# A decoder layer's projection stage: a third gate buffer, the convolution's last steps between the memory steps, and RMSNorm weights spread by TensorE

**Profiler page.** One profiled execution on the slowest core, in us unless ns is written; L12 is line 12 of the kernel. 1 busy time (PEld: TensorE's weight loads), 2 busy tenths in 40 slices (PEclk: granted clock), 3 DMA queues, 4 the chain that ended last, 5 costly groups with the idle time before them and its releaser, 6 DMA issues.

```text
span 1660.9 us, 32925 instructions; the slowest of 8 cores (1651.1 to 1660.9 us)
## 1 busy us (share of the span) xinstructions
PE 1595.3 (96%) x10968; PEld 966.3 (58%) x10968; DVE 755.0 (45%) x1815; ACT 936.8 (56%) x1863; POOL 64.9 (4%) x101
## 2 busy tenths in 40 slices
PE   3899799999999999999999999999999999999997
PEld 2466685446566666666665656565565655655443
DVE  4379996622343434344434433343343434343443
ACT  4534234562577777777777768665654644632432
POOL 1011100002000000000000000000000000101000
PEclk9999999999999999999999999999999999999999
DMA  9999972667414142415151506154261552639542
GB/s 252 235 190 193 194 155 51 140 188 193 102 58 97 58 91 70 95 59 103 58 115 39 142 19 151 26 137 89 65 146 33 134 98 62 135 70 196 179 141 88
DMA packets 51855, 192.96 MB, mean 116 GB/s; under 512 B 8048, under 2 KB 12784, under 8 KB 44144
## 3 DMA queue, kind: packets, MB, share of 16 engines
q0 software_dynamic: 13792, 65.54, 24.9%
q1 hardware_dynamic: 33456, 121.12, 23.0%
q10 hardware_dynamic: 4448, 4.19, 0.8%
HBM read 243.79 MB, written 12.58 MB: 154 GB/s over the span
## 4 chain that ended last, share of the span: by engine, by line
PE 77%; DVE 11%; DMA 6%; issue 3%; ACT 2%; DVEq 0%; POOL 0%; SPq 0%; ACTq 0%; POOLq 0%
PE pm L1064 25%; PE pm L1050 24%; DVE acc L806 9%; PE pO L1098 8%; PE pS L1085 7%; PE pm L1116 6%; PE pmm L677 5%; DMA xp<-x_all 2%; DMA xb<-x_halo 2%; DMA wv<-w_out 2%; DMA xb<-x_own 1%; DVE hb L818 1%; ACT P L1176 0%; ACT xp L262 0%; PE pmm L680 0%
## 5 line engine op out<-in xcount | busy, mean ns | idle before, releaser
L1050 PE MATMUL pm<-wv,xT 128*128 128x384 bf16 (+1 forms) x3072 | 515.6, 310 | 0.0
L1064 PE MATMUL pm<-xT,wk 128*128 128x512 bf16 x2048 | 505.9, 379 | 0.0
L1173 ACT ACTIVATE P<-pS,bdg,rstd 128x128 bf16<-128x128 f32 x512 | 233.0, 456 | 289.2 <-PE pS L1085 204.7
L1050 PEld LDWEIGHTS pm<-wv,xT 128*128 128x128 bf16 x3072 | 285.4, 98 | 117.1
L1064 PEld LDWEIGHTS pm<-xT,wk 128*128 128x128 bf16 x2048 | 184.5, 98 | 148.5
L1176 ACT ACTIVATE P<-pS,bnd,rstd 128x384 bf16<-128x384 f32 (+2 forms) x448 | 264.1, 590 | 0.0
L1098 PEld LDWEIGHTS pO<-V,P 128*128 128x128 bf16 x2304 | 189.3, 98 | 121.9 <-issue 7.1
L1098 PE MATMUL pO<-V,P 128*128 128x129 bf16 x2304 | 256.9, 221 | 1.3 <-DVE P L1271 1.0
L1085 PE MATMUL pS<-qT,KT 128*128 128x384 bf16 (+3 forms) x768 | 250.3, 326 | 3.6 <-ACT P L1176 2.8
L1179 ACT ACTIVATE P<-pS,bnd,rstd 128x384 bf16<-128x384 f32 (+2 forms) x256 | 169.8, 671 | 90.8 <-PE pS L1085 80.8
L1210 DVE CAST KT<-pm 128x512 bf16<-128x512 f32 x128 | 88.4, 691 | 234.2 <-PE pm L1064 234.0
(11 more groups left out here) (136 smaller groups left out, 867.8 us busy)
## 6 DMA issues: line engine op xcount, KB each, us to landing
xp<-x_all SPq DMA_DIRECT2D x128, 512.0 KB, 4.7
xT<-x_t POOLq DMA_DIRECT2D x32, 1024.0 KB, 13.3
wb<-w_pack POOLq DMA_DIRECT2D x44, 512.0 KB, 14.7
xp<-w_in SPq DMA_DIRECT2D x32, 512.0 KB, 5.6
xb<-x_own SPq DMA_DIRECT2D x8, 1024.0 KB, 14.5
xo<-x_own SPq DMA_DIRECT2D x8, 1024.0 KB, 6.1
out<-obuf SPq DMA_DIRECT2D x16, 512.0 KB, 2.7
wv<-w_out POOLq DMA_DIRECT2D x8, 512.0 KB, 20.2
```

The source lines that it names most:

```text
L1050: inst = e.matmul(out=pm[gi % 2][:, 0:w], lhsT=x_[:, k, i * 128:(i + 1) * 128], rhs=wv[:, k, c0:c0 + w], start=(k == 0), stop=(k == 15))
L1064: inst = e.matmul(out=pm[gi % 2][:], lhsT=wk[:, k, h * 128:(h + 1) * 128], rhs=x_[:, k, :], start=(k == 0), stop=(k == 15))
L1173: inst = e.activation(out=P[t % NPB][:, 0:128], in_=pS[t % 2][:, 0:128], func=AF.Exp, bias=bdg[c % 2][:, kt, h:h + 1], scale=r_)
```

**Starting point.**

- time, median of 2 runs: 1662.94 us (1662.68 to 1663.19)
- profiled execution, its time: 1662.78 us
- its span, slowest core (all cores): 1660.9 us (1651.1 to 1660.9)
- TensorE busy, share of the span: 1595.3 us, 96%
- VectorE, ScalarE busy: 755.0 us (45%), 936.8 us (56%)
- chain that ended last: TensorE, VectorE, DMA: 77%, 11%, 6%
- first V matmul of the second stage on the chain: 374.27 us
- VectorE's wait for the RMSNorm weights, at the start: 13.8 us
- weights load norm_g_rep, mem_norm_g_rep: 1024 KB each, 14.1 and 22.5 us to landing

**Computes.**

```python
h = rmsnorm(x, norm_g[l])                      # x: 8192 x 2048, f32
proj = h @ w_in[l]
(cv_a, cv_b, cv_gate, fq, fk, fv, f_logit, fox_gate, mq, mem_gate) = jnp.split(proj, SPLITS, axis=-1)

u = cv_a * jax.nn.sigmoid(cv_b)                # conv group, 512 channels
u = causal_depthwise_conv(u, conv_w[l], conv_b[l])        # 31 taps
u = jax.nn.silu(layernorm(u, conv_ln_g[l], conv_ln_b[l]))
y_conv = (u @ w_conv_pw[l]) * jax.nn.silu(cv_gate)

logf = jax.nn.log_sigmoid(f_logit + b_f[l])
y_fox = fox_attention(fq, fk, fv, logf) * jax.nn.silu(fox_gate)   # 8 heads, causal, forget bias

mk, mv = jnp.split(rmsnorm(mem, mem_norm_g[l]) @ w_mem_kv[l], 2, axis=-1)
y_mem = memory_attention(mq, mk, mv) * jax.nn.silu(mem_gate)      # 4 heads into 256 memory tokens

x = x + jnp.concatenate([y_conv, y_fox, y_mem], axis=-1) @ w_out[l]
return rmsnorm(x, final_g)
```

**Change tried.** The RMSNorm weights arrive as one row of 8 KB each; TensorE multiplies a one-row tile of ones with that row, 512 columns at a time, and VectorE copies the eight results from PSUM. A third gate buffer lies where the layernorm's mean comes later; the gate groups are moved in the order of the groups, the first to the front. The last 14 convolution steps stand two by two behind the first seven memory steps, the sums over channels and the layernorm four steps later than before. The transposes of the memory output stand two by two behind four of the "g" projections, and the folding of the K weights ("FK") is spread anew.

```diff
--- before.py
+++ after.py
@@ -31,4 +31,4 @@
 
-WGROUPS = [("b", 0), ("a", 0), ("b", 1), ("a", 1), ("mq", 0), ("mk", 0), ("mq", 1), ("mk", 1), ("fg", 0), ("mv", 0), ("fg", 1), ("mv", 1),
-           ("fg", 2), ("fg", 3), ("mg", 0), ("mg", 1), ("q", 0), ("q", 1), ("q", 2), ("q", 3), ("g", 0), ("g", 1)]
+WGROUPS = [("b", 0), ("a", 0), ("b", 1), ("a", 1), ("fg", 0), ("mq", 0), ("mk", 0), ("mq", 1), ("mk", 1), ("mv", 0), ("fg", 1), ("mv", 1),
+           ("mg", 0), ("fg", 2), ("mg", 1), ("fg", 3), ("q", 0), ("q", 1), ("q", 2), ("q", 3), ("g", 0), ("g", 1)]
 MOVING = ("fg", "mg", "mv")
@@ -285,2 +285,4 @@
             mg_rep = at("mgrep_1", [128, D], F32, A_WK + 20480)
+
+            grow = [at("grow_1", [128, D], F32, A_XP), at("mgrow_1", [128, D], F32, A_V + 8256)]
             hb = [at(f"hb_{i}", [128, D], BF16, A_X1 + 4096 * i) for i in range(4)]
@@ -291,3 +293,3 @@
             hTh = at("hTh_1", [128, 16, 256], BF16, A_V)
-            gfs = [at(f"gfs_{i}", [128, NJ, GW], BF16, A_V + 4096 * i) for i in range(2)]
+            gfs = [at(f"gfs_{i}", [128, NJ, GW], BF16, (A_V, A_V + 4096, A_WK + 28672)[i]) for i in range(3)]
             ymem = at("ymem_1", [128, NJ, 512], BF16, A_V)
@@ -321,3 +323,4 @@
             d_wb = [[sem(f"d_wb{i}{h}") for h in range(2)] for i in range(6)]
-            d_gsp = [sem("d_gsp0"), sem("d_gsp1")]
+            d_gsp = [sem("d_gsp0"), sem("d_gsp1"), sem("d_gsp2")]
+            GB = (0, 1, 0, 2)
             d_ycs, d_yms, d_wfst = sem("d_ycs"), sem("d_yms"), sem("d_wfst")
@@ -328,2 +331,3 @@
             s_u2, s_mvone = sem("s_u2"), sem("s_mvone")
+            s_gbm, s_gbe = sem("s_gbm"), sem("s_gbe")
             s_ms, s_mex, s_mpv, s_mrec, s_ym = sem("s_ms"), sem("s_mex"), sem("s_mpv"), sem("s_mrec"), sem("s_ym")
@@ -415,3 +419,3 @@
                         fv += 1
-            oslots += [("T", 10), ("T", 11), ("CV", 22, 124)]
+            oslots += [("T", 10), ("T", 11), ("CV", 22, 110)]
             for wi in range(4, 16):
@@ -420,3 +424,3 @@
                 put_group(wi)
-                behind = {"mq": (0, 1, 2, 3), "fg": (1, 4, 7) if wi == 8 else (2, 5), "mg": (2, 5)}.get(kind, ())
+                behind = {"mq": (0, 1, 2, 3), "fg": (1, 4, 7) if wi == 4 else (2, 5), "mg": (2, 5)}.get(kind, ())
                 tail = oslots[n0:]
@@ -440,14 +444,14 @@
                     oslots.append(("MS", r // 2 + 1))
-                if r == 4:
-                    oslots.append(("LS",))
-                if r in (5, 7):
-                    for qc in range(2):
-                        put("lm" if r == 5 else "lq", None, 0, qc)
-                if r in (9, 11):
-                    oslots.append(("SR", (r - 9) // 2))
-                if r == 8:
+                if r < 7:
+                    oslots.append(("CV", 110 + 2 * r, 112 + 2 * r))
+                if r == 6:
                     oslots.append(("RS",))
+                if r == 8:
+                    oslots += [("LA",), ("LS",)]
+                if r in (9, 11):
+                    for qc in range(2):
+                        put("lm" if r == 9 else "lq", None, 0, qc)
+                if r in (13, 14):
+                    oslots.append(("SR", r - 13))
                 if r >= 12:
-                    oslots.append(("U", r - 12))
-                if r >= 10:
                     oslots.append(("FK", fk))
@@ -455,4 +459,4 @@
             for i in range(8):
-                if i == 1:
-                    for j in range(NJ):
+                if 1 <= i < 5:
+                    for j in (2 * i - 2, 2 * i - 1):
                         put("ymt", None, j, 0)
@@ -462,6 +466,8 @@
                 if i < 4:
-                    oslots.append(("US", i))
+                    oslots.append(("U", i))
+                if 1 <= i < 5:
+                    oslots.append(("US", i - 1))
             for i in range(8):
                 put("pw", None, i // 2, i % 2)
-                if i in (3, 7):
+                if i % 2 == 1:
                     oslots.append(("FK", fk))
@@ -529,8 +535,7 @@
                     if t == 0:
+                        e.dma_start(out=grow[0][0:1, :], in_=g_rep_d[0:1, :]).then_inc(d_grep, 16)
+                        e.dma_start(out=grow[1][0:1, :], in_=mg_rep_d[0:1, :]).then_inc(d_mg, 16)
+                    if t == 1:
                         e.dma_start(out=ident[:], in_=ident_d).then_inc(d_ident, 16)
                     e.dma_start(out=xb[t % 4][:], in_=tile_src(t)).then_inc(d_xb[t % 4], 16)
-                    if t == 0:
-                        e.dma_start(out=g_rep[:], in_=g_rep_d).then_inc(d_grep, 16)
-                    if t == 7:
-                        e.dma_start(out=mg_rep[:], in_=mg_rep_d).then_inc(d_mg, 16)
                 e.dma_start(out=convw[:], in_=convw_d).then_inc(d_convw, 16)
@@ -583,2 +588,9 @@
             def p2_tensor(e):
+                e.wait_ge(s_cst, 1)
+                for b in range(2):
+                    e.wait_ge((d_grep, d_mg)[b], 16)
+                    for n in range(4):
+                        if b == 1:
+                            e.wait_ge(s_gbe, n + 1)
+                        e.matmul(out=pmo[n][:], lhsT=ones_f[0:1, :], rhs=grow[b][0:1, n * 512:(n + 1) * 512], start=True, stop=True).then_inc(s_gbm, 1)
                 for slot in oslots:
@@ -638,2 +650,4 @@
                             e.wait_ge(*ev_of[mi - 4])
+                        elif mi == 0:
+                            e.wait_ge(s_gbe, 8)
                         if kind == "b" and qc < 2:
@@ -744,3 +758,3 @@
                             e.wait_ge(s_ym, 32)
-                            e.wait_ge(s_lv, 12)
+                        e.wait_ge(s_lv, 6 + 2 * ct)
                         e.activation(out=u2T[:, ct, :], in_=acc[:, ct, :], func=AF.Silu, bias=convp[:, 2, ct:ct + 1],
@@ -770,5 +784,5 @@
                         elif kind == "fg":
-                            if gi >= 2 and t == 0:
-                                e.wait_ge(d_gsp[gi % 2], 16)
-                            inst = e.activation(out=gfs[gi % 2][:, t, :], in_=pm_[:, 0:GW], func=AF.Silu)
+                            if gi == 2 and t == 0:
+                                e.wait_ge(d_gsp[0], 16)
+                            inst = e.activation(out=gfs[GB[gi]][:, t, :], in_=pm_[:, 0:GW], func=AF.Silu)
                         elif kind == "mg":
@@ -780,3 +794,3 @@
                             e.wait_ge(*ev_of[mi])
-                            e.dma_start(out=gscr[:, :, gi * GW:(gi + 1) * GW].rearrange("j p c -> p j c"), in_=gfs[gi % 2][:]).then_inc(d_gsp[gi % 2], 16)
+                            e.dma_start(out=gscr[:, :, gi * GW:(gi + 1) * GW].rearrange("j p c -> p j c"), in_=gfs[GB[gi]][:]).then_inc(d_gsp[GB[gi]], 16)
                         if kind == "ymt" and t == NJ - 1:
@@ -792,3 +806,6 @@
                 e.memset(mv[:], 1.0).then_inc(s_mvone, 1)
-                e.wait_ge(d_grep, 16)
+                for b in range(2):
+                    for n in range(4):
+                        e.wait_ge(s_gbm, 4 * b + n + 1)
+                        e.tensor_copy(out=(g_rep, mg_rep)[b][:, n * 512:(n + 1) * 512], in_=pmo[n][:]).then_inc(s_gbe, 1)
                 cv, lv = Order(s_cv), Order(s_lv)
@@ -815,4 +832,3 @@
                         e.wait_ge(s_rcp, t + 1)
-                        if t == 10:
-                            e.wait_ge(d_mg, 16)
+                        e.wait_ge(s_gbe, 8)
                         e.scalar_tensor_tensor(out=h_[:], in0=x_[:], scalar=s_[:, 2:3], in1=(g_rep if t < 10 else mg_rep)[:],
@@ -836,4 +852,4 @@
                         if r == 0:
-                            for b in range(2):
-                                e.wait_ge(d_gsp[b], 32)
+                            e.wait_ge(d_gsp[0], 32)
+                            e.wait_ge(d_gsp[1], 16)
                         e.wait_ge(s_mpv, r + 1)
@@ -849,11 +865,12 @@
                         e.wait_ge(*ev_of[max(m for m, a in enumerate(accs) if a[:2] == ("a", 1))])
-                        if slot[2] == 124:
+                        if slot[2] >= 110:
                             e.wait_ge(*ev_of[nacc("a") - 1])
                         conv(slot[1], slot[2])
-                        if slot[2] == 124:
-                            for ct in range(1, 4):
-                                e.wait_ge(s_cv, 124)
-                                if ct > 1:
-                                    e.wait_ge(s_ls, ct - 1)
-                                e.tensor_tensor(out=mean[:], in0=acc[:, 0, :] if ct == 1 else mean[:], in1=acc[:, ct, :], op=ALU.add).then_inc(s_ls, 1)
+                    elif slot[0] == "LA":
+                        e.wait_ge(d_gsp[2], 16)
+                        for ct in range(1, 4):
+                            e.wait_ge(s_cv, 124)
+                            if ct > 1:
+                                e.wait_ge(s_ls, ct - 1)
```

(23 more changed lines are left out.)

**After the run.** Faster: a run takes 0.74% less time than it did.

The changed kernel takes 1651.37 us (median of 9 runs, 1649.27 to 1653.96) against 1663.52 us (8 runs): ratio 0.9926, 95% interval 0.9915 to 0.9936, some 12 us faster. The profiled execution took 1650.8 us, its span is 1649.3 us on core 6, which was also the slowest in the trace of before.

A forecast was written before the change was run, and what follows sets the result against it. TensorE and VectorE were taken to bound the first stage in turn; 12.5 + 3 + 2 + 5 = 22.5 us, less possible small losses, left about 20 to 22: forecast 1641 us, 8 times in 10 between 1630 and 1654.

The forecast's parts named there:

- both engines bound the stage in turn: First stage, up to about 374 us: TensorE and VectorE with the convolution, ending at 273 us, were said to bound it alternately.
- the start: Before the convolution: two loads of 1 MB less save 8.5 us, eight f32 matmuls cost 7 us; 5 us kept as gain.
- the halo load: At the kernel's start, the chain was said to wait 28.6 us on the halo tile while the queues are full.
- the change touches nothing behind 374 us: Behind the first V matmul, TensorE was said to be nearly full and unaffected by the change.
- the stall's 12.5: First stage, TensorE: the stall behind the gate store is removed, 12.5 us gained.
- 3 us of low clock behind it: Stretch after the gate stall, granted clock 0.73 with 15.3 us busy: about 3 us less at full clock.
- 2 us for the transposes: Gap of 3.6 us at 320 to 340 us: transposes spread over four projections should give some 2 us.
- VectorE falling level with TensorE: Memory steps: two convolution steps, 2.8 us, plus about 1.2 us against about 3.9 of TensorE; a tie may cost 2 us.
- the late sums: The sums over channels, moved to memory step 8, may cost one us more.
- The strongest way to a slower kernel: Slow weight matmuls and a later layernorm take all the gain and 5 us more: 1668 us.
- The first half: At the start, the eight weight matmuls run at half speed and hold every first tile.
- the second half: The layernorm, four steps later, holds the pointwise product and the folding of the K weights.

**Why the forecast had the right direction and about twice the gain.**

The forecast was 1641 us, 22 us faster; it came to 1651.4, 12 us faster (ratio 0.9926, interval 0.9915 to 0.9936), inside the range of 1630 to 1654 us.

**Main cause of the gain.** The first stage had two bounds in turn: TensorE stood 12.5 us because a gate group waited for an SBUF buffer to be stored, and VectorE reached the memory attention's steps only after all 124 convolution steps and three sums, at 273 us. Each bound hid the other. With the third buffer alone the kernel took as long as before (ratio 1.0003) and TensorE stood 13.3 us for the convolution instead; with the convolution's end moved alone (and the layernorm, the transposes and the folding of the K weights as changed) it was 4.8 us faster and TensorE still stood 14.9 us at the gate; with both, and the RMSNorm weights loaded as before, the stage ended 17.1 us earlier and the ratio was 0.9914. The forecast's reading, that both engines bound the stage in turn, was right.

**Main cause of the shortfall, first part: the start.** The forecast gave 5 us for two loads of 1 MB that became one row each. The first convolution step came at 89.3 us against 89.1 (means of the cores), and with the two loads put back in the changed kernel the ratio was 0.9914 (0.9894 to 0.9933) against 0.9926, and the stage ended at 353.5 us against 353.2: nothing. The step that failed was to read the halo load, 28.6 us on the chain of the slowest core, as what the start waits for. On that core TensorE stood 2.1 us in the stretch of 60 to 83 us, and the convolution began 91.7 us into the run, the latest of the eight. On core 0 TensorE was busy all of 60 to 83 us in the kernel before as well; there a load of x left the chain with the change, and the normalizing step behind it began at 48.0 us before and at 48.3 after; what holds that step in the changed kernel no run tested.

**Second part: behind the stage.** The forecast said that the change touches nothing behind 374 us, so that what the stage gains the kernel gains. The stage came 17.4 us earlier, but ScalarE's logarithm of the forget gates stands, in program order, behind eight squares of x whose loads did not keep up. On the slowest core TensorE came to its first cumulative sum 19.4 us earlier and the logarithm only 14.4. Ahead of TensorE by 1.6 us before, it was now 3.6 us late, and the granted clock between 380 and 400 us was 0.84, where it had been 1.00. Over the eight cores the first cumulative sum gained 14.2 us of the 17.4 and the whole kernel 12.1. With three of the squares put behind the logarithm the wait went, the clock stayed at 1.00, and the kernel took 1645.4 us, 18 us less than before (ratio 0.9891, interval 0.9878 to 0.9905): the 6 us were the price of that order. The same move in the kernel before changed nothing (0.9993), so the wait was made by the change. It came with the part that moves the convolution's end and spreads the folding of the K weights anew: with that part alone every core waited 0.6 to 2.8 us, with the gate buffer alone one core waited 0.2. On the slowest core the loads fell behind in two ways: the first began 2.2 us later against the first V matmul, as it needs one of three buffers that the folding of the K weights uses too, and this folding ended 2.6 us behind the first V matmul instead of 2.9 ahead of it; and from the first load to the end of the logarithm passed 43.0 us instead of 40.0. No run took these two apart, so it stays open which of them weighs more.

The Trainium skill says in "TensorE: Matmul & The Clock Gate", section "Architectural detail", that ScalarE's and VectorE's queues are strictly first in, first out. The trace agrees: the gates' logits were ready at 383.1 us, the squares ended at 392.8, and the logarithm began then.

**The terms within the stage.** The forecast had the memory steps begin 15.5 us earlier, by the stall's 12.5 and 3 us of low clock behind it. Both did go, but the steps began 10.8 us earlier (mean). The new order of the groups brought TensorE waits of 3.4 us for VectorE, which empties the projection's results from PSUM between convolution steps; the third buffer and the new order alone bring 3.3 us of them on every core, and the kernel before has none. Waits for ScalarE's copy of the memory keys, 0 to 2.0 us, are not new: three cores of the kernel before had 1.3 to 1.5. From the memory steps to the first V matmul the stage got 6.6 us shorter, where the forecast had 2 us for the transposes less up to 3 for VectorE falling level with TensorE and for the late sums. Neither cost much: TensorE ran the first eight memory steps without a wait for VectorE on the chain, and the late sums cost 0.8 us. And there was a gain that the forecast had not counted. On the slowest core TensorE stood 3.4 us of this part instead of 5.9, but its busy time for the same work also fell, from 107.1 to 102.9 us, with the granted clock at 1.00 instead of 0.95 on average: before, the windows of 275 to 300, 320 to 340 and 340 to 360 us stood at 0.93, 0.95 and 0.88. From the first memory score to the first V matmul, before and then after:

```profile
261.20:374.10 112.90, 107.05 (x538) 50.33 (x536) 52.32 (x85) 61.06 (x83) 9.22 (x11) 0.95 0.57 135
```

```profile
248.30:354.60 106.30, 102.90 (x539) 49.14 (x538) 61.56 (x92) 55.80 (x79) 9.24 (x11) 1.00 0.63 138
```

The two errors offset each other by luck, so the stage's 17.4 us is near the 17.5 that the forecast had without the start.

**The strongest way to a slower kernel** was, in the forecast, that the eight weight matmuls run at half speed and hold every first tile, and that the later layernorm holds the folding of the K weights. The first half came true without a cost that shows: the matmuls took 14.0 us, not 7, and the first normalized tile came 1.4 us later than before (mean), but by the convolution's start the difference was 0.2 us. Of the second half the folding did end later against the first V matmul, as said above; whether the layernorm was what held it no run shows.

**What to carry to other kernels.**

When two engines bound a stage in turn, removing one wait only moves it: the two parts here were worth 0 and 5 us alone and 14 together. Before the gain of a stage is put down as the kernel's, look at the first place behind it where another engine is only just in time (here 0.2 to 6.1 us over the cores, 1.6 on the slowest), since a stage that ends earlier than that engine can follow turns the slack into a wait. Read a wait for a load on more than the slowest core; what only that core shows is not what the program gains.

**What the runs showed of the hardware.**

The first matmuls of the changed kernel ran at half the speed of later ones, for longer than the forecast had allowed. The eight f32 matmuls of one row (two instructions each) took 14.0 us, 0.875 us an instruction, while four f32 instructions of 128 rows at 298 us took 1.72 us, 0.43 each. The one-row matmuls were not run at the later speed anywhere, but other work around them says the same. In the changed kernel, core 6, sixteen transposes of one shape took 1.86 to 1.87 us in each of four batches from 20.4 to 31.9 us and 1.06 at 40 us, and sixteen bf16 matmuls of one shape took 5.43 us and, 6 us later, 3.62. So TensorE, busy from 2.9 to 16.9 us, was still slow at 31.9:

```profile
31.90 1.87 PE L607 MATMUL pSm<-ident,hb 128*128 128x128 bf16 x16 [1.23 <-DVE hTo L847]
34.71 5.43 PE L691 MATMUL pmm<-hTo,wb 128*128 128x512 bf16 x16 [0.94 <-DVE hTo L847]
39.98 1.06 PE L607 MATMUL pT<-ident,hb 128*128 128x128 bf16 x16
40.87 3.62 PE L691 MATMUL pmm<-hTo,wb 128*128 128x512 bf16 x16
```

The profile's granted clock is 1.00 in all of this stretch, so it does not show the change of speed; the durations do. The Trainium skill names in "TensorE: Matmul & The Clock Gate", section "Part 1: The HAM clock gate", two clocks, 1.2 GHz at rest and 2.4 GHz when busy, and warns under "Seeing it yourself" that the clock's trace events are not always reliable. The ratios of 0.875 to 0.43 and of 1.87 to 1.06 are near that of the two clocks, and the column of 1.00 is in keeping with the warning.
